# Moving the copies of the later gate and up slices from ScalarE to VectorE in the expert passes

**Profiler page.** One profiled execution on the slowest core, in us unless ns is written; L12 is line 12 of the kernel. 1 busy time (PEld: TensorE's weight loads), 2 busy tenths in 40 slices (PEclk: granted clock), 3 DMA queues, 4 the chain that ended last, 5 costly groups with the idle time before them and its releaser, 6 DMA issues.

```text
span 975.3 us, 14993 instructions
## 1 busy us (share of the span) xinstructions
PE 928.8 (95%) x4315; PEld 407.9 (42%) x4316; DVE 474.7 (49%) x765; ACT 434.5 (45%) x645; POOL 412.5 (42%) x342
## 2 busy tenths in 40 slices
PE   3999999999999997999999999999999999999994
PEld 1644444577555552333333333333333333333331
DVE  1327779787147873334434443443344334433356
ACT  4211221477344432544454455455545554554532
POOL 0311443000001126566666566656665766666301
PEclk9999999999999999999999999999999999999997
DMA  9964543250322979899999999999999999999995
GB/s 367 358 239 175 213 172 108 99 216 2 130 86 99 367 270 357 320 404 398 394 397 383 407 402 404 404 401 400 403 398 382 394 393 381 385 381 383 361 348 134
DMA packets 68594, 300.28 MB, mean 308 GB/s; under 512 B 20779, under 2 KB 22283, under 8 KB 39507
## 3 DMA queue, kind: packets, MB, share of 16 engines
q1 hardware_dynamic: 41668, 261.69, 67.0%
q0 software_dynamic: 25840, 36.05, 13.6%
q10 hardware_dynamic: 1056, 2.18, 0.6%
HBM read 285.37 MB, written 62.92 MB: 357 GB/s over the span
## 4 chain that ended last, share of the span: by engine, by line
PE 87%; DMA 4%; DVE 3%; issue 3%; ACT 1%; SPq 1%; POOL 0%; DVEq 0%; ACTq 0%; POOLq 0%
PE psum L1299 35%; PE psum L1314 17%; PE psum L1052 13%; PE psum L1143 3%; PE psum L1123 3%; PE psum L1114 2%; DMA wring<-expert_sums 2%; PE psum L1090 2%; PE psum L1325 2%; PE psum L1262 2%; DMA ring<-in_w_ada 2%; PE psum L1028 1%; PE psum L1285 1%; PE psum L1107 1%; PE psum L1166 1%
## 5 line engine op out<-in xcount | busy, mean ns | idle before, releaser
L1299 PE MATMUL psum<-wring,xres 128*64 x832 | 367.5, 594 | 5.6 <-issue 3.8
L1299 PE MATMUL psum<-rows,xres 128*64 128x512 f32 x832 | 367.5, 594 | 0.0
L588 POOL DMA_INDIRECT xg<-h_rows,gidx x208 | 221.7, 1066 | 92.5 <-issue 88.8
L1299 PEld LDWEIGHTS psum<-wring,xres 128*64 128x64 f32 x832 | 111.9, 137 | 214.1 <-issue 208.6
L1314 PE MATMUL psum<-wring,rows 128*64 x416 | 187.1, 592 | 1.1 <-ACT rows L842 1.1
L1314 PE MATMUL psum<-rows 128*64 128x512 f32 x416 | 187.1, 592 | 0.0
L852 ACT COPY rows<-wring 128x1024 f32 x104 | 108.8, 1046 | 95.2 <-PE psum L1299 77.6
L1830 DVE SCALAR_TENSOR_TENSOR rows<-rows,slot_w,psum 128x256 f32<-128x256 f32 x52 | 25.0, 480 | 217.9 <-issue 116.7
L1798 DVE STREAM_TRANSPOSE xres<-xg 128x1024 f32<-128x1024 f32 x52 | 107.1, 2059 | 38.7 <-issue 24.9
L909 ACT COPY xres<-psum 128x1024 f32<-128x1024 f32 x51 | 51.6, 1012 | 156.1 <-PE psum L1314 124.8
L1299 PEld LDWEIGHTS psum<-rows,xres 128*64 128x64 f32 x832 | 111.9, 137 | 0.0
(11 more groups left out here) (280 smaller groups left out, 999.5 us busy)
## 6 DMA issues: line engine op xcount, KB each, us to landing
wring<-in_w_e_gate SPq DMA_DIRECT2D x64, 1024.0 KB
wring<-in_w_e_up SPq DMA_DIRECT2D x64, 1024.0 KB
wring<-in_w_e_down SPq DMA_DIRECT2D x64, 1024.0 KB
ring<-in_w_ada SPq DMA_DIRECT2D x20, 1024.0 KB, 5.1
wring<-expert_sums SPq DMA_DIRECT2D x8, 1024.0 KB, 13.2
ring<-in_w_in SPq DMA_DIRECT2D x3, 2048.0 KB, 25.8
heads<-in_w_ada SPq DMA_DIRECT2D x4, 1024.0 KB, 23.3
ring<-in_w_out SPq DMA_DIRECT2D x1, 4096.0 KB, 13.6
```

The lines of the kernel that those rows point to most:

```text
L588: pool.indirect_dma_start(xg[q][:, 256 * s:256 * s + 256], None, hrows, bass.IndirectOffsetOnAxis(gidx[:, q, s:s + 1].bitcast(U32), 0), bo ...
L1299: last = pe.matmul(pp[2][SUB * g:SUB * g + SUB, 512 * q:512 * q + 2 * F] .rearrange("p (u f) -> p u f", u=2), xT[:, q, k, SUB * g:SUB * g ...
```

**Timings so far.**

| what | value |
|---|---|
| median of three timed runs | 980.08 us (980.01 to 982.19) |
| profiled execution, its own time | 977.07 us |
| its span | 975.3 us |
| TensorE busy | 928.8 us, 95% |
| VectorE busy | 474.7 us, 49% |
| ScalarE busy | 434.5 us, 45% |
| GpSimd busy | 412.5 us, 42% |
| TensorE share of the chain that ended last | 87% |
| 440 to 920 us: TensorE busy | 476.84 of 480.00 us, granted clock 1.00 |
| 440 to 920 us: DMA engines' busy share | 1.02, at 394 GB/s |
| 440 to 915 us: TensorE's waits, gate and up products | 1.4 us for issue, 0.7 us for the VectorE copy of slices 0 to 3 |

**Computes.**

```python
def expert_block(args):
    tok, wb, e = args
    xb = t_pad[tok]
    yb = swiglu(xb, w_e_gate[e], w_e_up[e], w_e_down[e])   # (silu(x @ wg) * (x @ wu)) @ wd
    return yb * wb[:, None]
...
routed = jax.ops.segment_sum(yb.reshape(P, d), slot_tok, num_segments=T + 1)[:T]
```

**Change tried.** The copies of slices 4 to 7 go from ScalarE to VectorE, as the first work of each pass there. Both halves now count on one semaphore, four counts a pass. ScalarE's first such copy, ahead of its first SiLU, and those in its last passes are gone, and the order of its last passes is shorter by them. The clearing of the second gather buffer gets a semaphore of its own.

```diff
-            pool.memset(xg1[:], 0.0).then_inc(s_pz, 1)
+            pool.memset(xg1[:], 0.0).then_inc(s_xgz, 1)
...
-            def copy_later_gate_up(p, w0):
-                w = wring[:, bass.ds(w0, 2 * CW)].rearrange("p (u k f) -> p u k f", u=2, k=KD)
-                for k in range(0, HELD_KS, 2):
-                    act.wait_ge(s_gur, p * 2 + (k // 2 + 1))
-                    act.copy(cur_g[:, :, k:k + 2, :], w[:, :, HELD_KS + k:HELD_KS + k + 2, :]).then_inc(s_cgl, 1)
...
             def open_pass(p, q):
                 w = down_weights(p)
-                held = gate_up_place(p + 1)
                 block_silu(q, p + (NT + 1))
-                return w, held
+                return w
...
             def close_pass(p, q, w):
                 keep_y(p + (NT + 1), 1 - q, p * 16 + 16 * q)
                 scatter_index(p - 1, 1 - q)
-                copy_weights(p, *w)
-
-            copy_later_gate_up(0, gate_up_place(0))
+                copy_down(*w)
+
             w = open_pass(0, 0)
...
             scatter_index(-1, 1)
-            copy_weights(0, *w)
+            copy_down(*w)
...
             act.wait_ge(s_dn, passes(NT - 1))
             act.copy(ylast, pp[1]).then_inc(s_yev, 1)
             scatter_index(more * 2 + (LEAST - 3), 2)
-            copy_later_gate_up(passes(-2), held)
             copy_down(*down_weights(more * 2 + (LEAST - 2)))
-            w = down_weights(more * 2 + (LEAST - 1))
-            held = gate_up_place(more * 2 + (LEAST - 1))
             block_silu(0, passes(NT - 1))
-            copy_later_gate_up(passes(-1), held)
             act.wait_ge(s_hm, passes(NT - 1))
             block_silu(1, passes(NT))
             act.wait_ge(s_dn, passes(NT))
-            copy_down(*w)
+            copy_down(*down_weights(more * 2 + (LEAST - 1)))
...
                     if k % 2 == 0:
-                        pe.wait_ge(s_cgu if k < HELD_KS else s_cgl, p * 2 + (k % HELD_KS // 2 + 1))
+                        pe.wait_ge(s_cgu, p * 4 + (k // 2 + 1))
...
+            def copy_later_gate_up(p, w0):
+                w = wring[:, bass.ds(w0, 2 * CW)].rearrange("p (u k f) -> p u k f", u=2, k=KD)
+                for k in range(0, HELD_KS, 2):
+                    dve.wait_ge(s_gur, p * 2 + (k // 2 + 1))
+                    dve.tensor_copy(cur_g[:, :, k:k + 2, :], w[:, :, HELD_KS + k:HELD_KS + k + 2, :]).then_inc(s_cgu, 1)
...
             with dve.Fori(0, last, 2) as i:
+                _, w0 = gate_up_weights(i)
                 for q in range(2):
+                    copy_later_gate_up(i + q, w0)
                     e, w0 = gate_up_weights(i + (q + 1))
                     turn_block(1 - q, i * 32 + 64 * (q + 1))
                     gather_index(i + (q + 3), 1 - q)
...
             for k in range(-4, 0):
                 q = k % 2
+                _, w0 = gate_up_weights(more * 2 + (LEAST + k))
+                copy_later_gate_up(passes(k), w0)
                 if k < -1:
```

More of the change, by code:

```diff
@@ L288, in build @@
         s_wrow = [sem(f"ada_half_row_loaded{i}") for i in range(2)]
-        s_pz = sem("ada_sums_and_second_block_cleared")
+        s_pz = sem("ada_sums_cleared")
         s_pmul = sem("ada_half_row_times_silu")
@@ L361, in build @@
         s_idx = sem("slot_table_kept")
-        s_cgu = sem("first_gate_up_copied")
-        s_cgl = sem("later_gate_up_copied")
+        s_cgu = sem("gate_up_copied")
         s_gur = sem("held_gate_up_read")
@@ L379, in build @@
         s_routed = sem("all_scattered")
+        s_xgz = sem("second_block_cleared")
         s_yin = [sem(f"rows_of_tile_loaded{i}") for i in range(NT)]
@@ L615, in _ @@
             gather(0, 0, 1)
-            pool.wait_ge(s_pz, 2)
+            pool.wait_ge(s_xgz, 1)
             gather(1, 1, 1)
@@ L842, in copy_down @@
                     act.copy(cur_d[:, j, :], wring[:, bass.ds(w0 + j * D, D)]).then_inc(s_cdn, 1)
-            def gate_up_place(p):
-                e = act.value_load(tab[0:1, bass.ds(p * 2 + 3, 1)], min_val=0, max_val=E - 1)
-                return act.snap(((e + 1) % NB) * EW)
-            def copy_later_gate_up(p, w0):
-                w = wring[:, bass.ds(w0, 2 * CW)].rearrange("p (u k f) -> p u k f", u=2, k=KD)
-                for k in range(0, HELD_KS, 2):
-                    act.wait_ge(s_gur, p * 2 + (k // 2 + 1))
-                    act.copy(cur_g[:, :, k:k + 2, :], w[:, :, HELD_KS + k:HELD_KS + k + 2, :]).then_inc(s_cgl, 1)
             def scatter_index(p, q):
@@ L916, in open_pass @@
                 w = down_weights(p)
-                held = gate_up_place(p + 1)
                 block_silu(q, p + (NT + 1))
-                return w, held
-            def copy_weights(p, w, held):
-                copy_later_gate_up(p + 1, held)
-                copy_down(*w)
+                return w
             def close_pass(p, q, w):
@@ L956, in _ @@
             scatter_index(more * 2 + (LEAST - 5), 1)
-            copy_weights(passes(-4), *w)
-            w, held = open_pass(more * 2 + (LEAST - 3), 1)
+            copy_down(*w)
+            w = open_pass(more * 2 + (LEAST - 3), 1)
             act.wait_ge(s_dn, passes(NT - 2))
```

**Estimate beforehand.** The prediction took TensorE to bound the kernel where the change acts, with the DMA engines as full. Steady passes gave nothing and the start of the expert passes 1.8 us: 980.1 - 1.8 = 978.3 us, range 975.2 to 982.0.

**Effect.** Change in run time: +7.8%.

| what | before | after |
|---|---|---|
| median of ten timed runs | 978.53 us (977.11 to 982.19) | 1058.57 us (1045.9 to 1066.06) |
| ratio to before | | 1.078, 95% interval 1.0745 to 1.0824 |
| profiled execution, its own time | 977.07 us | 1065.94 us |
| its span | 975.3 us | 1063.8 us |
| TensorE busy | 928.8 us | 955.3 us |

The change costs 80.0 us by the medians. The profiled execution after lies 7 us above its median, so its differences are a little larger (88.5 us by the spans).

The account below looks back on a forecast made before the run.

Parts of the forecast that it names:

- TensorE bounds the passes: Where the change acts, 440 to 915 us, TensorE bounds the kernel; a pass takes about 10.7 us of closely packed products.
- The copies fit on VectorE: In each steady pass VectorE makes two copies, 0.70 us each, in place of ScalarE's two of 1.05 us; gain nothing.
- the first time in the sum: In a steady pass, VectorE ends its first copy near 745.2, before the third pair of slices is due at 745.84.
- Gathers start about 2 us later: In steady passes gathers start about 2 us later, like the transposes needing them; gating holds or slips by 0.4 us.
- The start of the expert passes: At the start of the expert passes, a prompt VectorE removes up to 4 us; half counted, 1.8 us.
- The strongest way to a slower kernel: VectorE's transpose waits for a late gather, delaying gating and next copies: 0.1 us in each of 50 passes, 985 us.

**Why the prediction was wrong.**

The forecast was 978.3 us, within 975.2 to 982.0 us, and the kernel took 1058.57 us, 80.0 us more than before.

**The cause.** A pass multiplies eight slices of the gate and up weights; the two copies in question put slices 4 to 7 over slices 0 to 3. TensorE tells the copying engine by semaphore that slices 0 and 1, and then 2 and 3, are read. In the changed kernel the first of these signals arrives more than 0.3 us late in 34 of the 46 passes of the loop (profiled execution), by 1.78 us in the mean of all 46 and up to 4 us, because it falls into GpSimd's last gather and the two scatters that follow it without a pause. TensorE then waits for the copy: 68.0 us ahead of slice 4 and 6.6 us ahead of slice 6 in these passes, and 12.3 us are lost because it comes back from the longer waits at half rate. The change brought GpSimd's run onto the signals by putting VectorE's transpose behind the two copies; the gathers wait for the transpose. With the copies left on ScalarE and the transpose alone made to wait for both of them, the kernel took 1035.2 us against 980.6 us: 54.6 us from the shift in time alone. With the transpose made to wait for the first copy alone, it took 979.0 us against 979.3 us.

Point by point:

- **TensorE bounds the passes, at about 10.7 us each: right.** The 46 passes took 10.76 us each before. This is also why every late signal cost time at once.
- **The copies fit on VectorE: right in duration, wrong in start.** A copy took 737 ns in the mean, as foreseen (0.70 us). The step that failed is the first time in the sum: "ScalarE began its first copy at 744.49, so VectorE should end it near 745.2". It took the start of the copy as fixed by the products' end. But the start depends on when the signal arrives, and that depends on what GpSimd does at the time. In one of the latest passes the products ended at 750.89 and the copy began at 755.12.
- **Gathers start about 2 us later together with the transposes that need them, so nothing happens: wrong.** Against the transposes they did keep their place. Against TensorE they moved: the last gather ended 2.23 us before the first signal in the kernel before, and 0.18 us after it in the changed one (medians). The shift was checked against its consumer and not against everything else that goes on at the new time. In the kernel before GpSimd stood idle between its last gather and its first scatter for 2.3 us in the median, just ahead of the signals; in the changed one for 0.3 us. Closing that pause by a later transpose alone cost 55 us, and no share of busy time shows it.
- **The start of the expert passes gains about 1.8 us, half of up to 4, since ScalarE comes late to its first SiLU and its next copy behind copies and register work: right in sign, too small, and wrong in its reason.** The first two passes took 21.0 us instead of 25.8 us; half of 4 would have been 2.0. But ScalarE had not been late. In the kernel before its copy ended at 376.97 and its register work too, the products of the first pass ended at 379.43, and their signal is recorded at 381.22; the SiLU began at 381.24. The signal for the next copy was due at 386.09 and is recorded at 388.63; the copy began at 388.81. GpSimd was in its scatters and gathers both times. In the changed kernel the same two signals came about 0.02 us after their products, at 380.19 and 384.10. So the prediction had two samples of the mechanism in front of it and read them as work of ScalarE; a reader who asks what ScalarE did in the 2.7 us between the products' end and the copy's start could have found it.
- **The strongest way to a slower kernel was a late gather in the transpose, 985 us: wrong in kind and size.** In the changed kernel the transpose waited for a gather once, 3.4 us, ahead of the first pass.

What each run says of the share of VectorE: the transpose moved alone gives 55 of the 80 us. Of the 25 us left, about 10 are in half-rate products (12.3 against 2.5 us) that follow the longer waits, and the waits themselves are longer (74.6 against 52.3 us ahead of slices 4 and 6). Why they are longer when VectorE copies is not shown; VectorE's in-order work, which hands each late signal on to the next transpose and the next gathers, is a likely reason. With the copies on VectorE and one scatter of two left out the kernel took 1013.4 us, and with memsets in the scatters' place 998.4 us. The kernel before took 979.3 us beside that last run, so under its schedule the copies on VectorE cost at most those 19 us, part of which is the memsets' own hindrance to the copies (1236 ns against 694 ns). Holding the scatters back until the copies were made took the waits ahead of slice 4 down to 3.5 us, and still the kernel took 1050.4 us, since gathers and scatters then landed too late.

By what path GpSimd's indirect DMAs hold back an update from TensorE stays open. Their issue by GpSimd and the traffic that they cause were not separated: with one scatter of two left out the writes to HBM fell from 62.92 to 35.66 MB, and with memsets for both to 12.59 MB. Nor is it shown why some signals that fall into such a run come at once: with the transpose moved alone 19 first signals that fell into a gather came within 0.15 us. Instruction fetch is no help as a rival: the instruction queues moved the same 0.23 and 0.13 MB before and after. The Trainium skill ("Perfetto Trace Analysis", section "Tensor Engine Instruction (MATMUL, LD_WEIGHTS)") says that the profile's end of a product is an estimate, and that the semaphore update is pushed and spread only after it. The trace agrees: the update followed the shown end by 0.02 us in every one of the 46 first signals before, and by up to 4.0 us after.

**What to carry to other kernels.**

When a change moves work in time without adding any, list what else happens at the new time, and above all which signals of the bounding engine fall into GpSimd's runs of indirect DMAs. Look at the idle time between two such runs as a part of the schedule: here a pause of 1 to 2 us ahead of a signal decided over 55 us. And when an engine starts late, look first whether its signal was late before putting it down to the engine's own work. Where a wait is ended by "remote" or "issue" and the products it is for had long ended, compare the recorded semaphore update with that end before blaming the engine that waited.

**What the runs showed of the hardware that was not expected.**

- Semaphore updates from TensorE came up to 4.0 us after the end of their products while GpSimd issued its last gather and two scatters without a pause; they came 0.02 us after it when GpSimd had idled about 1 us before the scatters. With the scatters replaced by memsets 43 of 46 came within 0.86 us, and with the scatters held back behind the copies 41 of 46 within 0.3 us.
- The delay is the same for a waiting VectorE and a waiting ScalarE: copies began 4.2 us and 2.7 us after the end of the products.
- After waits of over 3 us ahead of slice 4 TensorE mostly came back at half rate (6 of 7 in the changed kernel), after waits of 2.0 to 2.2 us mostly not (1 of 12). After one of 3.35 us it had its products 0.86 us apart instead of 0.43 us, with a granted clock of 0.72 over the next 6 us: part of the stretch at 1.2 GHz, the rest at 2.4 GHz.
- A VectorE copy of 1024 numbers a partition took 694 ns beside indirect DMAs of GpSimd and 1236 ns beside its memsets (medians).
